# Two transformer blocks on one core: entry by token tile, spread compressed scores, paired squares, a shorter gate table and one filler piece a step

## What was changed

The statistics, root, offset and scaling of x now go by token tile, with a fixed order on ScalarE and VectorE, and the last two tiles are scaled in halves. Only the two vectors that the first layer norm needs are staged in front; the others are turned behind the first two weight tiles, which have an order of their own (`first_two`). The compressed scores of a mixer are put between the chunks of the next weight tile. In the row statistics behind the experts two squares are added on VectorE before TensorE sums them, with a ring of four in place of two. The table of gates for the last slot is built from the sums of both choices. In the second attention each step has one filler piece of six chunks in place of three of two, and the values of a step come one step later.

```diff
             def row_statistics():
                 pe.wait_ge(h_taken, 1)
-                for i in range(KT):
-                    pe.wait_ge(lsq_ready, 3 * KT + i + 1)
+                for j in range(KT // 2):
+                    pe.wait_ge(lsq_added, 3 * (KT - 1) + j + 1)
                     for t in range(ST):
-                        last = pe.matmul(bank[4][:, t:t + 1], sq[:, i % 2, t * P:(t + 1) * P], mean_w[:, 0:1],
-                                         start=(i == 0 and t == 0), stop=(i == KT - 1 and t == ST - 1))
+                        last = pe.matmul(bank[4][:, t:t + 1], sq_ring[2 * j % 4][:, t * P:(t + 1) * P], mean_w[:, 0:1],
+                                         start=(j == 0 and t == 0), stop=(j == KT // 2 - 1 and t == ST - 1))
                     last.then_inc(sq_used, 1)
                 for t in range(ST):
...
 
-            pe.wait_ge(sem_id, 16)
-            pe.wait_ge(sem_stage, 16 * STAGED)
-            for r, rows in enumerate(STAGE_ROWS):
-                last = pe.transpose(bank[7][:, r * P:r * P + rows], stage[0:rows, r, :], cst[0:rows, K_ID:K_ID + rows])
-            last.then_inc(par_T, 1)
-            pe.wait_ge(par_ready, 3)
+            pe.wait_ge(sem_id, 16 * (EARLY + 1))
+            pe.transpose(bank[7][:, 0:EARLY_ROWS], stage[0:EARLY_ROWS, 0, :], cst[0:EARLY_ROWS, K_ID:K_ID + EARLY_ROWS]) \
+              .then_inc(par_T, 1)
+            pe.wait_ge(par_ready, 1)
             for t in range(ST):
-                pe.wait_ge((x_stats, x_std)[t % 2], (ST + 1, 1)[t % 2] + t // 2 + 1)
                 for k in range(KT):
+                    if t < 2 and k == 0:
+                        pe.wait_ge(x_std, (3, 5)[t])
+                    elif t == 2 and k in (0, KT // 2):
+                        pe.wait_ge(x_std, 6 if k == 0 else 8)
+                    elif t == 3 and k == 0:
+                        pe.wait_ge(x_stats, X_RIGHT)
+                    elif t == 3 and k == KT // 2:
+                        pe.wait_ge(x_std, 9)
                     ins = pe.transpose(bank[k][:, t * P:(t + 1) * P], x_tok[:, t, k * P:(k + 1) * P], ident)
                     if t == ST - 1:
                         ins.then_inc(x_T, 1)
-            pe.wait_ge(sem_cst, 16)
             pe.wait_ge(setup_done, 5)
...
+            def vectors_turned():
+                pe.wait_ge(hl_ready, KT)
+                pe.wait_ge(sem_stage, 16 * STAGED)
+                for r, rows in enumerate(STAGE_ROWS):
+                    last = pe.transpose(bank[7][:, r * P:r * P + rows], stage[0:rows, r, :],
+                                        cst[0:rows, K_ID:K_ID + rows])
+                last.then_inc(par_T, 1)
+                pe.wait_ge(sem_cst, 16)
+
+            def first_two(hi, lo, ready_hi, ready_lo):
+
+                pe.wait_ge(head_done, 2)
+                pe.wait_ge(hh_ready, 2)
+                pe.wait_ge(x_stats, X_RIGHT + 2)
+
+                def heads(k):
+                    ready_hi(k)
+                    for n in range(2):
+                        pe.matmul(bank[n][:, :], head[n][:, k, :], hi[:, k, :], start=(k == 0), stop=False)
+
+                for k in range(FIRST_HEADS):
+                    heads(k)
+                pe.wait_ge(weights_split, 2)
+                for k in range(KT):
+                    for n in range(2):
+                        pe.matmul(bank[n][:, :], rest[n][:, k, :], hi[:, k, :], start=False, stop=False)
+                    if k + FIRST_HEADS < KT:
+                        heads(k + FIRST_HEADS)
+                for k in range(KT):
+                    ready_lo(k)
+                    for n in range(2):
+                        last = pe.matmul(bank[n][:, :], head[n][:, k, :], lo[:, k, :], start=False, stop=(k == KT - 1))
+                        if k == KT - 1:
+                            last.then_inc(tile_done, 1)
 
             def mixer(l):
                 n0 = BASE_MIX[l]
                 first = 3 if l else 2
                 if l == 0:
-                    pe.wait_ge(hl_ready, first)
-                together(n0, HH, HL, *normed(KT * 2 * l), third=(l == 1))
+                    first_two(HH, HL, *normed(0))
+                    vectors_turned()
+                else:
+                    together(n0, HH, HL, *normed(KT * 2 * l))
                 tiles(n0 + first, M_GATES - first, HH, HL)
 
                 pe.wait_ge(w1_landed, 16 * 7 * (l + 1))
...
                 tiles(n0 + M_KEYS[3], 1, HH, HL)
-                compressed_scores(l)
-                tiles(n0 + M_V, 2, HH, HL)
+                tile(n0 + M_V, HH, HL, ready=lambda k: compressed_scores(l, k // 2) if k % 2 else None)
+                tile(n0 + M_V + 1, HH, HL)
 
                 for b in range(2):
...
-            def compressed_scores(l):
-
-
-                pe.wait_ge(kcvc_ready, 2 * (l + 1))
-                for t in range(4):
-                    taken(pe, BASE_MIX[l] + M_Q + t)
-                for t in range(HEADS // 2):
-                    for i in range(ST):
-                        c = (t * ST + i) * NCMP
-                        for r in range(2):
-                            rows = slice(HD * r, HD * r + HD)
-                            last = pe.matmul(bank[3 + r][:, c:c + NCMP], Q[rows, t, i * P:(i + 1) * P],
-                                             KC[rows, t // 2, :], start=True, stop=True)
-                last.then_inc(cs_done, 1)
+            def compressed_scores(l, t):
+
+                if t == 0:
+                    pe.wait_ge(kcvc_ready, 2 * (l + 1))
+                    for q in range(4):
+                        taken(pe, BASE_MIX[l] + M_Q + q)
+                for i in range(ST):
+                    c = (t * ST + i) * NCMP
+                    for r in range(2):
+                        rows = slice(HD * r, HD * r + HD)
+                        last = pe.matmul(bank[3 + r][:, c:c + NCMP], Q[rows, t, i * P:(i + 1) * P],
+                                         KC[rows, t // 2, :], start=True, stop=True)
+                if t == HEADS // 2 - 1:
+                    last.then_inc(cs_done, 1)
 
             def attention(l):
...
                 fill(FILL // 2)
                 scores2(0)
                 for s in range(STEPS2):
-                    fill(FILL // 3)
                     if s + 1 < STEPS2:
                         scores2(s + 1)
-                    fill(FILL // 3)
+                    fill(FILL)
+                    turn(s)
+                    if s >= 1:
+                        values(s - 1)
                     if s % ST == 3 and s + 1 < STEPS2:
                         values_turned(s // ST + 1)
-                    turn(s)
-                    fill(FILL // 3)
-                    values(s)
+                values(STEPS2 - 1)
 
             attention2()
...
                 lane.settle()
                 for i, k in enumerate(CHUNKS):
                     act.wait_ge(h_taken, max(i, 1))
-                    if i >= 2:
-                        act.wait_ge(sq_used, i - 1)
-                    act.activation(sq[:, i % 2, :], H[:, k, :], ACT.Square).then_inc(lsq_ready, 1)
+                    if i >= 4:
+                        act.wait_ge(sq_used, (i - 2) // 2)
+                    act.activation(sq_ring[i % 4], H[:, k, :], ACT.Square).then_inc(lsq_ready, 1)
 
             def root():
 
-                act.wait_ge(sq_used, KT)
+                act.wait_ge(sq_used, KT // 2)
                 act.activation(nst[:, 1, :], bank[4][:, 0:ST], ACT.Sqrt, bias=eps[:, 1:2]).then_inc(lstd_ready, 1)
 
...
                         normed(t - 1)
                 normed(ST - 1)
 
+            def x_root(t):
+                act.wait_ge(x_stats, STAT_AT[t])
+                act.activation(xsd[:, t:t + 1], xmv[:, t, 1:2], ACT.Sqrt, bias=eps[:, 0:1]).then_inc(x_std, 1)
+
+            def x_normed(t, lo, hi):
+                act.wait_ge(x_stats, OFF_AT[t])
+                act.activation(x_tok[:, t, lo:hi], x_tok[:, t, lo:hi], ACT.Identity, bias=xof[:, t:t + 1],
+                               scale=xsd[:, t:t + 1]).then_inc(x_std, 1)
+
             act.wait_ge(setup_done, 5)
-            act.wait_ge(x_stats, ST)
-            act.activation(xsd[:, :], xmv[:, :, 1], ACT.Sqrt, bias=eps[:, 0:1]).then_inc(x_std, 1)
-            act.wait_ge(x_stats, ST + 1)
-            for t in range(1, ST, 2):
-                act.activation(x_tok[:, t, :], x_tok[:, t, :], ACT.Identity, bias=xof[:, t:t + 1],
-                               scale=xsd[:, t:t + 1]).then_inc(x_std, 1)
-            make_head(0)
-            make_head(1)
-            make_head(2)
-            act.wait_ge(par_ready, 3)
+            act.activation(root0[:, :], ones[:, 0:1], ACT.Sqrt, bias=eps[:, 0:1])
+            x_root(0)
+            x_root(1)
+            x_normed(0, 0, D)
+            x_root(2)
+            x_normed(1, 0, D)
+            x_normed(2, 0, S)
+            x_root(3)
+            x_normed(2, S, D)
+            x_normed(3, S, D)
+            act.wait_ge(par_ready, 1)
```

(113 more changed lines are left out.)

## The computation

```python
h = layer_norm(x, ln_in_g, ln_in_b)
for l in range(DEPTH):                      # DEPTH = 2
    m = hybrid_mixer(h, w_in[l], ...)       # attention by compressed, selected and window keys
    h = layer_norm(ALPHA * h + m, ln1_g[l], ln1_b[l])
    if l % 2 == 0:
        f = swiglu(h, ffn_wg[l // 2], ffn_wu[l // 2], ffn_wd[l // 2])
    else:
        f = moe_swiglu(h, moe_router[l // 2], ...)      # top 2 of 8 experts
    h = layer_norm(ALPHA * h + f, ln2_g[l], ln2_b[l])
x = h
h = rms_norm(x, g_norm) * (1.0 + scale) + shift         # scale, shift, gate = silu(c) @ w_mod + b_mod
x_rnn, z_rnn, q, k, v, z_attn, g_r, g_a = split(h @ w_in_2)
...                                                     # recurrence -> y_rnn
o = dilated_attention_mixture(rope(q), rope(k), v)      # -> y_attn
merged = sigmoid(g_r + b_r) * y_rnn + sigmoid(g_a + b_a) * y_attn
out = rms_norm(x + gate * (merged @ w_o), g_final)
```

## Baseline

| | before |
|---|---|
| median of the runs | 2391.4 us |
| lowest run | 2390.53 us |
| profiled execution, its own time | 2387.53 us |
| its span in the trace | 2385.7 us |
| PE busy | 2309.1 us (97%) |
| DVE / ACT / POOL busy | 1457.0 / 1184.2 / 546.0 us |
| share of PE in the chain that ended last | 85% |
| share of DVE, DMA, ACT in that chain | 6%, 4%, 2% |
| mean granted clock of TensorE | 0.982 |

### One profiled run, no edit

The page is one execution under the profiler, slowest core; times in us unless marked ns, Lnnn a source line. Parts: engine busy times, 40 slices in busy tenths (PEclk is TensorE's granted clock), DMA queues, the critical chain, the costliest instruction groups (busy, mean ns, idle before and its releaser), DMA issues.

```text
span 2385.7 us, 30582 instructions
## 1 busy us (share of the span) xinstructions
PE 2309.1 (97%) x11066; PEld 1839.3 (77%) x11066; DVE 1457.0 (61%) x2160; ACT 1184.2 (50%) x1615; POOL 546.0 (23%) x230
## 2 busy tenths in 40 slices
PE   6999999999999999999999999999989999999998
PEld 5766777788887766678888888888867788778786
DVE  5277675611162576689889888988887562354332
ACT  3244342222233344277777777777764743333333
POOL 3211333434422211210000000000022354432342
PEclk9999999999989999999999999999998999999999
DMA  7211237933334211379999999999971233222231
GB/s 219 63 45 45 63 107 232 278 88 92 110 91 110 63 45 45 120 280 382 369 386 388 383 361 388 386 386 364 376 257 54 85 101 97 82 69 71 63 97 62
DMA packets 321672, 435.51 MB, mean 183 GB/s; under 512 B 15088, under 2 KB 259232, under 8 KB 321568
## 3 DMA queue, kind: packets, MB, share of 16 engines
q1 hardware_dynamic: 301924, 402.58, 48.4%
q10 hardware_dynamic: 17340, 23.17, 3.1%
q0 software_dynamic: 2304, 8.39, 0.9%
HBM read 409.97 MB, written 22.02 MB: 181 GB/s over the span
## 4 chain that ended last, share of the span: by engine, by line
PE 85%; DVE 6%; DMA 4%; ACT 2%; issue 1%; POOL 0%; ACTq 0%; SPq 0%; DVEq 0%; POOLq 0%
PE bank L820 20%; PE bank L1216 18%; PE bank L824 10%; PE bank L1227 9%; PE bank L1092 5%; PE bank L1395 5%; DMA mod_raw<-in_w_mod_dram 2%; PE bank L1067 2%; PE bank L1128 2%; PE bank L1109 2%; PE bank L1235 1%; PE bank L861 1%; DVE mod_sum L2146 1%; PE bank L975 1%; PE bank L865 1%
## 5 line engine op out<-in xcount | busy, mean ns | idle before, releaser
L760 POOL TENSOR_TENSOR rest<-raw,head 128x1024 fp32r<-128x1024 f32 (+1 forms) x210 | 524.6, 2504 | 1066.9 <-ACT head L1525 1036.4
L2434 DVE TENSOR_TENSOR rest_m<-raw_m,head_m 128x1408 fp32r<-128x1408 f32 (+1 forms) x405 | 576.5, 1456 | 85.9 <-ACT head_m L1595 80.5
L1595 ACT ACTIVATE head_m<-raw_m 128x1408 fp32r<-128x1408 f32 (+1 forms) x405 | 495.6, 1251 | 108.8 <-DMA raw_m<-in_moe_wu_dram 38.9
L1525 ACT ACTIVATE head<-raw 128x1024 fp32r<-128x1024 f32 (+1 forms) x210 | 225.6, 1077 | 257.2 <-PE bank L824 186.3
L820 PE MATMUL bank<-HH,head 128*128 128x512 f32 x760 | 309.6, 407 | 7.4 <-ACT head L1525 4.1
L820 PE MATMUL bank<-HL,head 128*128 128x512 f32 x760 | 304.5, 401 | 0.0
L1216 PE MATMUL bank<-head_m,XH 128*128 128x512 f32 x720 | 277.8, 386 | 0.8 <-DVE rest_m L2434 0.8
L1216 PE MATMUL bank<-rest_m,XH 128*128 128x512 f32 x720 | 271.1, 377 | 0.0
L1216 PE MATMUL bank<-head_m,XL 128*128 128x512 f32 x720 | 271.0, 376 | 0.0
L824 PE MATMUL bank<-HH,rest 128*128 128x512 f32 x760 | 192.7, 395 | 0.0
L820 PEld LDWEIGHTS bank<-HH,head 128*128 128x128 f32 x760 | 145.2, 191 | 48.4 <-issue 10.0
(11 more groups left out here) (441 smaller groups left out, 3858.8 us busy)
## 6 DMA issues: line engine op xcount, KB each, us to landing
raw_m<-in_moe_wg_dram SPq DMA_DIRECT2D x120, 704.0 KB, 8.3
raw_m<-in_moe_wu_dram SPq DMA_DIRECT2D x120, 704.0 KB, 7.3
raw_m<-in_moe_wd_dram SPq DMA_DIRECT2D x165, 512.0 KB, 5.3
raw<-in_w_in_dram SPq DMA_DIRECT2D x110, 512.0 KB, 4.0
raw<-in_w_o_dram SPq DMA_DIRECT2D x24, 512.0 KB, 4.0
mod_raw<-in_w_mod_dram ACTq DMA_DIRECT2D x12, 1024.0 KB, 6.5
raw<-in_ffn_wg_dram SPq DMA_DIRECT2D x22, 512.0 KB, 3.9
raw<-in_ffn_wu_dram SPq DMA_DIRECT2D x22, 512.0 KB, 3.8
```

Of the source, the lines that this page charges most:

```text
L760: pool.tensor_tensor(rest[slot][:, 0:kt, :], raw[slot][:, 0:kt, :], head[slot][:, 0:kt, :], ALU.subtract).then_inc(weights_split, 1)
L1525: act.activation(head[slot][:, 0:kt, :], raw[slot][:, 0:kt, :], ACT.Copy).then_inc(head_done, 1)
L1595: act.activation(head_m[at_ % HEADS_M][:, 0:w], raw_m[at_ % RAWS][:, 0:w], ACT.Copy) \
L2434: dve.tensor_tensor(rest_m[at_ % RAWS][:, 0:w], raw_m[at_ % RAWS][:, 0:w], head_m[at_ % HEADS_M][:, 0:w], ALU.subtract).then_inc(gran_spli ...
```

## On the chip

The edit hardly moved the run time (-0.39%).

The changed kernel takes 2380.45 us (median of 6 runs, 2378.64 to 2385.51) against 2390.87 us of the kernel before beside it: a ratio of 0.9961 with a 95% interval of 0.9951 to 0.9971, 9.3 us less, within 2%. The profiled execution took 2385.51 us by its own time (span 2383.7 us); it is the slowest of the six, and the profiled executions of before and after lie only 2.0 us apart. So the two traces are compared stage by stage, and what a part is worth is taken from the timed runs further down.

A forecast was written before the change was run, and what follows sets the result against it. PE was taken as the bound, busy 2309.1 of 2385.7 us, its waits some 75 us. Terms of -8.5, -3, -2.5, -1 and +1 us sum to -14 us, giving 2377 us, 8 in 10 between 2368 and 2387.

The forecast's parts named there:

- compressed scores: Compressed scores spread over the next weight tile: they end later, and attention already waits for V behind them; +1 us.
- squares: Row statistics: half of 10.9 us of one-column products goes, VectorE gets four adds of 0.7 us; -2.5 us.
- gate table: Gate table of the last expert slot: PE's wait of 1.0 us for it goes; -1 us.
- later stages only shift: Whole kernel: all of the predicted change sits on PE's path, so later stages should only shift.
- Way in: Start, x by token tile: first two tiles end 9.4 us earlier, less 0.9 us for the vectors' transposes; about -8.5 us.
- Second attention: Second attention: later values and one filler piece hide most of PE's 5.2 us PT wait, first matmuls shorten; -3 us.
- The rival of 2405 us: Later values delay ScalarE's copies, spread scores delay V: a microsecond in each of 32 steps, about 2405 us; no separate chance.

## Review

### Why the prediction was right or wrong

The forecast was a gain of 14 us, to 2377 us; 2380.45 was measured, 9.3 us of gain (6.9 to 11.7), inside the range. That the total came out so near is in part luck, for errors in both directions offset one another: three of its five terms missed (compressed scores, squares, gate table), and so did its closing step, that later stages only shift.

**Main cause.** The new way in carries most of the gain. Alone it makes the kernel 7.2 us faster (2382.88 us, ratio 0.997, 0.9957 to 0.9983). The spread compressed scores alone give 3.6 us, the second attention's new order alone 2.9 us, and the short gate table with the squares in pairs costs 3.6 us. The sum, 10.1 us, fits the 9.3 us of the whole within the intervals.

**Way in, forecast -8.5 us: the mechanism held.** The forecast let the first projection matmul come at 16.7 us and the first two tiles end at 29.8; they came at 18.3, for the statistics of the last token tile ended at 13.1 and not near 11.2 us, and at 29.6. The third weight tile starts 8.9 us earlier. The 7.2 us measured has an interval of 4.1 to 10.3, which holds 8.5.

**"Later stages should only shift": this step failed.** Of the 8.9 us, 3.9 were left 27 us later in the profiled execution. An earlier PE asks for its Q bank sooner, but VectorE works in order and stands before a DMA of the doubled keys, followed by four copies. That DMA was issued 8.8 us earlier, but it took 6.7 us to land instead of 2.8, so the keys came only 5.0 us earlier, and the kernel before had had 0.7 us to spare at this place. PE waits 3.2 us, and its next 16 matmuls take 5.51 us instead of 3.73. With the first Q tile taken ahead of that wait the gap is gone, the compression starts 8.1 us earlier than before the change, and the kernel takes 2378.07 us against 2392.51 of the kernel before beside it (ratio 0.9943, 0.993 to 0.9957, where the change has 0.9961, 0.9951 to 0.9971); this also took away a wait of 2.4 us for Q in layer 1 that the kernel before had as well. In three kernels with this way in and the old order on VectorE, PE waited 0.4, 3.2 and 5.1 us, and the four copies took 4.0, 6.8 and 9.0 us, the slow ones beside GpSimd's weight splits. What it is in executions without a profile cannot be seen.

**Second attention, forecast -3 us: right.** The wait for the copied PT fell from 5.2 to 3.3 us, the busy time of the first matmuls of the pieces from 88.9 to 83.6 us; alone this part measured -2.9 us (-5.0 to -0.7). The rival of 2405 us, a microsecond lost in each of 32 steps, did not come about, for neither the wait for PT nor that for V grew (32 us on top of 2377 would also be 2409).

**Compressed scores, forecast +1 us: wrong sign.** The forecast saw scores that end later and a wait for V behind them that grows. That wait did not change, 1.8 us a layer. What the forecast passed over stood in the trace before: behind 64 small matmuls in one block (4.24 us) the 16 matmuls of the next tile took 6.47 us instead of 3.73, at a granted clock of 0.50 for most of them. In four groups of 16 among wide matmuls the clock stays at 1.00, and scores and tile take 10.4 us for 12.6. Alone this part measured -3.6 us (-5.7 to -1.4).

**Squares in pairs, forecast -2.5 us: failed in the price of an addition.** It was put at 0.7 us, and the wait of PE for the sums at nothing. In the changed kernel three of the four took 1.72, 1.40 and 1.40 us, beside GpSimd's splits, and only the one after the splits 0.69. PE saved 3.5 us of products (32 of them in the source, 64 instructions in the trace before) and waits 5.0 us for sums, where it had waited 1.0 us for squares. From the end of the products on the slot's rows to PE's products with the root, the stage takes 19.8 us in the traces of before and after alike. With these two parts alone it takes 21.4 us, of which 1.6 are 16 transposes ahead of the sums that ran at a clock of 0.53 (3.55 us for 1.97). The Trainium skill states in SBUF — State Buffer, SBUF: two separate sides, that VectorE and GpSimd share a port pair that one of them holds for a whole instruction while the other waits, for a VectorE instruction with two SBUF inputs too when GpSimd reads SBUF. The trace agrees in the doubled time; only the overlap is shown, not the port.

**Gate table, forecast -1 us: the wait went, the gain did not arrive.** The last expert slot's products end 7.7 us earlier, of which 3.5 us were there at the slot's start. The products on its rows start only 3.5 us earlier and end 0.5 us earlier. In between ScalarE, in order, waits for three weights to land before it copies the slot's rows: PE's wait went from 1.4 to 5.7 us, and its 16 products, at the lower clock for most of the time, from 7.2 to 10.2 us. The loads of these weights were issued some 8 us earlier than before, but took 13.6 to 14.9 us to land instead of 8.8 to 10.1. With the copy put ahead of the weights the wait is 1.2 us, the products take 7.5, and the kernel 2376.24 us against 2392.51 (ratio 0.994, 0.9926 to 0.9954), the lowest median measured here.

Between squares and table the cost of 3.6 us (1.4 to 5.7) is not divided by a timed run. In the trace of both parts alone, waits for rows and sums (4.3 and 5.2 us) and the slow products (8.7 us for 7.2) are all there. From the last transposes of the slot before to PE's products with the root, the three traces with both parts and the old order on ScalarE take 91.7 to 93.0 us, the four without these parts 88.5 to 90.5, and the one with the copy put ahead 86.2.

### What to carry to other kernels

Before an engine's gain is counted to the end, look at the next points where it needs something from an in-order engine, and at what that engine stands before there: behind a DMA or a late weight, an earlier PE may only wait longer and then run at the lower clock (5.7 us of wait and 3 us of slow products here). Put the small copy that frees PE ahead of such a wait. An addition moved to VectorE is to be priced beside what GpSimd does at that time, and a run of small matmuls by the clock of the stretch behind it as well as by its own busy time.

### What the runs showed of the hardware that was not expected

- TensorE's clock fell without a pause of PE in the profile. Before the change, PE was busy all of the 5.4 us that hold the 64 small matmuls (31 columns each) and the start of the next tile, and the granted clock there was 0.79: 1.00 when the small matmuls began, 0.50 from 98.3 us, shortly before their end, in layer 0. With the same matmuls in four groups of 16 among wide ones it was 1.00, in both layers.
- DMAs that were issued earlier did not land as much earlier: the doubled keys took 6.7 us to land instead of 2.8, three weights 13.6 to 14.9 us instead of 8.8 to 10.1.
- VectorE's copies of 64x512 fp32 took 0.43 us, and about 2.5 us while GpSimd split weights; additions of 128x512 took 0.69, and 1.39 to 2.40.
- Low stretches come and go between executions, in code that the change does not touch: 64 products in the sorting of tokens took 7.38 us at clock 1.00 in the profile before and 10.33 us at 0.69 in the one after, 10.3 us also with the second attention's order alone, and 7.4 us again in both kernels with one order changed. Why, and how much of the spread of one kernel's executions (6.9 us in the changed kernel) comes from it, is open.
